# A hybrid encoder block: where two ScalarE bank copies and one VectorE product stand in their queues

## The diff under test

In the first Strassen instance of each half ScalarE's copy C22 moves from behind `ahead(2)`, `ahead(3)` and, for a gate instance, one `silu` to a place behind `ahead(1)`. ScalarE's copy C11 moves from behind the weight copies 3, 4, 5 and 6 to a place behind copy 3. VectorE's `up_open(w, 6)` moves from behind four `block_sum` and one `weight_lo` to a place ahead of them. No instruction is added or taken away.

```diff
@@ instance(n), ScalarE
             if j == 2:
                 ahead(0)
                 ahead(1)
+                take_snap(n, SNAP_C22)
             ahead(2)
             ahead(3)
             if gate:
                 silu(n, 0, 1)
-            take_snap(n, SNAP_C22)
+            if j > 2:
+                take_snap(n, SNAP_C22)
             ahead(4)
...
@@ rest(n), ScalarE
             w = n // N_INST
-            for s in range(3, N_STEP):
+            weight_hi(n, 3)
+            take_snap(n, SNAP_C11)
+            for s in range(4, N_STEP):
                 weight_hi(n, s)
-            take_snap(n, SNAP_C11)
             for kk in range(4):
                 block_hi(w, 4, kk)
...
@@ opening(w), VectorE
             weight_sum(n, 1)
+            up_open(w, 6)
             for kk in range(4):
                 block_sum(w, 4, kk)
             weight_lo(n, 2)
-            up_open(w, 6)
             up_open(w, 7)
```

## The program it belongs to

```python
D_MODEL, SEQ, D_FF = 1024, 1024, 2816

def swiglu(h, w_gate, w_up, w_down):
    return (jax.nn.silu(h @ w_gate) * (h @ w_up)) @ w_down

x = x + 0.5 * swiglu(rms_norm(x, ff1_norm[l]), ff1_w_gate[l], ff1_w_up[l], ff1_w_down[l])
...
x = x + 0.5 * swiglu(rms_norm(x, ff2_norm[l]), ff2_w_gate[l], ff2_w_up[l], ff2_w_down[l])
```

## Where the time went without the edit

| | us |
|---|---|
| median of three runs | 1632.67 |
| lowest and highest | 1632.67, 1633.96 |
| profiled execution, its own time | 1632.67 |
| its span in the profile | 1631.0 |
| TensorE matmul busy (98%) | 1601.4 |
| VectorE busy (67%) | 1095.2 |
| ScalarE busy (44%) | 713.0 |

### One profiled run, no edit

One profiled execution on the slowest core, in us unless ns is written; L12 is line 12 of the kernel. 1 busy time (PEld: TensorE's weight loads), 2 busy tenths in 40 slices (PEclk: granted clock), 3 DMA queues, 4 the chain that ended last, 5 costly groups with the idle time before them and its releaser, 6 DMA issues.

```text
span 1631.0 us, 22013 instructions
## 1 busy us (share of the span) xinstructions
PE 1601.4 (98%) x7540; PEld 1315.0 (81%) x7540; DVE 1095.2 (67%) x1722; ACT 713.0 (44%) x1311; POOL 527.5 (32%) x953
## 2 busy tenths in 40 slices
PE   7999999999999999999999999999999999999998
PEld 5778888888888888788877787788888888888886
DVE  5866667766579886753358767756666666677765
ACT  6443444333334445431557644533334443344452
POOL 4004788777767777432030160000000000000011
PEclk8999999999999999999999999999999999999998
DMA  6346333334488544775430131233333333875443
GB/s 214 116 115 109 113 118 129 129 132 144 161 314 269 137 135 131 256 202 135 91 142 14 40 128 66 91 110 125 127 104 103 104 103 126 314 264 148 123 110 123
DMA packets 151031, 229.01 MB, mean 140 GB/s; under 512 B 18448, under 2 KB 87696, under 8 KB 147344
## 3 DMA queue, kind: packets, MB, share of 16 engines
q1 hardware_dynamic: 147856, 220.04, 42.2%
q0 software_dynamic: 3072, 7.62, 2.4%
HBM read 153.47 MB, written 74.15 MB: 140 GB/s over the span
## 4 chain that ended last, share of the span: by engine, by line
PE 88%; DVE 7%; ACT 2%; issue 1%; POOL 1%; DMA 0%; POOLq 0%; DVEq 0%; SPq 0%; ACTq 0%
PE bank L1133 28%; PE bank L1134 28%; PE bank L1135 28%; DVE hblo L2297 1%; DVE ws_lo L2261 1%; PE bank L1159 1%; PE bank L1298 1%; PE bank L1431 1%; ACT sco L1982 1%; ACT hT_hi L1678 1%; DVE htmp L2208 0%; PE bank L1616 0%; PE bank L1434 0%; POOL ssq L2860 0%; PE bank L1167 0%
## 5 line engine op out<-in xcount | busy, mean ns | idle before, releaser
L1133 PE MATMUL bank<-hbhi,ws_lo 128*128 128x512 f32 x1056 | 414.0, 392 | 8.5 <-DVE ws_lo L2261 4.8
L1134 PE MATMUL bank<-hblo,ws_hi 128*128 128x512 f32 x1056 | 411.9, 390 | 0.0
L1135 PE MATMUL bank<-hbhi,ws_hi 128*128 128x512 f32 x1056 | 411.8, 390 | 0.0
L1133 PEld LDWEIGHTS bank<-hbhi,ws_lo 128*128 128x128 f32 x1056 | 198.7, 188 | 55.4 <-DVE ws_lo L2261 6.4
L2860 POOL TENSOR_TENSOR ssq<-ssq,sqt 128x512 f32<-128x512 f32 x25 | 34.7, 1388 | 642.7 <-ACT sqt L1662 640.6
L1133 PE MATMUL bank<-d_hi,ws_lo 128*128 128x512 f32 x616 | 240.6, 391 | 0.0
L1135 PE MATMUL bank<-d_hi,ws_hi 128*128 128x512 f32 x616 | 239.8, 389 | 0.0
L1134 PE MATMUL bank<-d_lo,ws_hi 128*128 128x512 f32 x616 | 239.7, 389 | 0.0
L1135 PEld LDWEIGHTS bank<-hbhi,ws_hi 128*128 128x128 f32 x1056 | 198.8, 188 | 41.5
L1134 PEld LDWEIGHTS bank<-hblo,ws_hi 128*128 128x128 f32 x1056 | 198.8, 188 | 41.3 <-issue 0.5
L1730 ACT ACTIVATE loc<-bank 128x512 f32<-128x512 f32 x160 | 95.6, 597 | 254.9 <-PE bank L1135 254.9
(11 more groups left out here) (298 smaller groups left out, 2618.0 us busy)
## 6 DMA issues: line engine op xcount, KB each, us to landing
b_scratch<-loc SPq DMA_DIRECT2D x42, 1024.0 KB, 7.4
d_in<-b_scratch SPq DMA_DIRECT2D x154, 256.0 KB, 3.2
raw2a<-in_ff_w_up_dram SPq DMA_DIRECT2D x44, 512.0 KB, 4.9
loc<-in_ff_w_gate_dram SPq DMA_DIRECT2D x36, 512.0 KB, 4.8
xT<-x_scratch SPq DMA_DIRECT2D x12, 1024.0 KB, 6.8
x_scratch<-xT SPq DMA_DIRECT2D x5, 2048.0 KB, 8.2
dw_lo_place<-in_ff_w_down_dram SPq DMA_DIRECT2D x8, 1024.0 KB, 7.6
x_in<-in_x_dram SPq DMA_DIRECT2D x8, 512.0 KB, 6.8
```

The costliest lines, as they stand in the source:

```text
L1133: nc.tensor.matmul(o, wl, rh, start=first, stop=False, skip_group_check=chain)
L1134: nc.tensor.matmul(o, wh, rl, start=False, stop=False, skip_group_check=chain)
L1135: return nc.tensor.matmul(o, wh, rh, start=False, stop=last, skip_group_check=chain)
```

## A guess before measuring

TensorE was taken as the bound where the change acts: four stops, 4.8 us, less perhaps 0.2 us for copy D; the sum was written 1632.67 - 4.7 = 1628.0 us, range 1626.6 to 1630.2 us.

## On the chip

About level: a run takes 0.32% less time than it did.

| | before, us | after, us |
|---|---|---|
| median, 8 runs each | 1633.06 | 1628.08 |
| lowest and highest | 1632.46, 1634.25 | 1627.28, 1628.78 |
| span of the profiled execution | 1631.0 | 1626.3 |

The ratio is 0.9968, with a 95% interval of 0.9960 to 0.9977: 5.0 us faster.

What follows compares the result with a forecast made beforehand.

Steps and rivals of the forecast that it cites:

- 4.8 us less 0.2 us: First Strassen instances: four TensorE stops, two in each half, 4.8 us in all, less perhaps 0.2 us for copy D.
- both stops: TensorE in each half: 0.69 us before product 0, 1.72 us before product 6; the change was to remove both.
- The rival forecast: Product 6 really hangs on VectorE's subtraction; delays cost 2.3 us, up product's gain lost: 1635.0 us; no separate chance given.
- The delay that it charged for: Two copies moved ahead each delay ScalarE's later weight copies by 0.58 us, VectorE passes it on: 2.3 us over both halves.
- The first stop: TensorE's 0.69 us before product 0, waiting for the opening's third up product; product 0 was to start 0.69 us sooner.
- The step that was mis-sized: TensorE's stops before products 0 and 6 taken as 0.69 and 1.72 us, with perhaps 0.2 us off for copy D.
- The step that failed: Behind the first Strassen instances TensorE paces the following ones, so the gain lasts: 4.8 us less perhaps 0.2 us.

## Review

### Why the prediction was right, and where it was off

The forecast was 1628.0 us, down from 1632.67; measured were 1628.08 us, down from 1633.06. Direction, size and place held. Two of its steps were off, and that their errors nearly cancelled was luck. The forecast's own terms, 4.8 us less 0.2 us, make 4.6 us; it took off 4.7 us.

**The main cause.** In the first Strassen instance of each half TensorE's product 6 stood still until ScalarE had copied the PSUM bank that product 6 writes, and that copy (C22) stood in ScalarE's queue behind weight copies and a silu that follow VectorE. With that copy alone moved ahead, each first instance took 20.7 us instead of 22.7, and the kernel 1628.01 us against 1632.69 us. That is 4.0 us of the 5.5 us that the two instances gave back with the whole change. The time of the whole kernel does not show the rest: the whole change took 1628.08 us, and 1628.12 us when it was measured again, no less than C22 alone (4.7 us below the kernel before run beside it with C22 alone, 5.0 and 6.0 us with the whole change, with intervals that overlap).

**The name in the trace.** The trace put both stops down to VectorE's weight subtraction; the forecast went by the code instead and named the up product and copy C22. That step was right: after the change product 6 began at 88.31 us and the named subtraction at 90.24 us, and product 0 also began before the subtraction named for it. The rival forecast, a slower kernel because TensorE really hangs on that subtraction, falls with this. The delay that it charged for, 0.58 us for each weight copy behind a copy moved ahead, did not come either: these weight copies ran at 75.72 and 87.35 us, before at 75.85 and 87.47 us, which is sooner by as much as the opening ended sooner (71.08 against 71.20 us).

**The first stop.** The forecast was that product 0, which waits for the opening's third up product on VectorE, starts sooner once that product moves ahead of the block sums, and that ScalarE's copy of product 0's bank (C11), for which product 2 waits, must then move too. Both held. With up product and C22 moved but C11 left, TensorE stopped at product 2 for the copy and the instance took 20.6 us, no more than 0.1 us better than with C22 alone. With C11 as well it took 20.0 us. So the up product and C11 are one step, worth 0.7 us of the instance in each half. Moved without C22 they were worth nothing: product 6 then stopped for 2.49 us instead of 1.72.

**The step that was mis-sized: the stops' lengths as the trace gives them.** The forecast took 0.69 and 1.72 us from the rows, 2.41 us in each half, less about 0.1 us for copy D, for which product 3 waits. The instances gave back 2.78 and 2.72 us. The idle time in a row counts from the end of the matmul before, which is modelled at 0.39 us from its start, while matmuls in a row start every 0.23 us; 0.39 - 0.23 = 0.16 us of each stop is hidden so. The tile groups (three passes of one weight tile, 0.68 us each when undisturbed) are also slower behind a stop, 0.77, 0.70 and 0.69 us. By the starts of tile groups the two stops of before cost 75.57 - 71.20 - 5 x 0.68 = 0.97 us and 93.93 - 88.53 - 5 x 0.68 = 2.00 us. Copy D cost 0.14 us and a first group slower by 0.09 us, 0.23 us in each half, twice what was allowed for. The Trainium skill, page "TensorE: Matmul & The Clock Gate", section "Part 2: What happens when you issue a matmul", says that the drain of one matmul overlaps the fill of the next, so a lone matmul takes longer than its share of a stream. The trace fits that without proving it: in the kernel after, copy C11, which waited for the last matmul of product 0, began 0.42 us behind that matmul's start (74.68 and 74.26 us), where matmuls in a row start 0.23 us apart; how much of the 0.42 us the signal to ScalarE took, no row shows.

**The step that failed: that the whole gain lasts to the end.** The forecast had TensorE pace everything behind the two instances and the gain untouched. The 5.5 us did not all arrive: in both profiles of the whole change TensorE was granted about half its clock for 3 to 4 us near 675 us, at the mixer's first norm, and lost 1.6 us there, which no profile of before or of a part of the change shows. In the first of them eight one-column matmuls at the very end took 1.05 us instead of 1.87, 0.8 us the other way, which the second did not repeat. 5.5 - 1.6 + 0.8 = 4.7 us, the difference of the spans, 1631.0 and 1626.3 us. In the second, with a span of 1627.9 us, 3.1 us arrived: 5.5 - 1.6 - 0.8, because its opening ended 0.8 us later than before (71.99 against 71.20 us). So the larger stops and the slow stretch made up for each other, and by that luck the forecast's sum came out closer than its terms.

**What stays open.** Whether the change, or its move of up product and C11, causes the slow stretch. A hint and no more: the mean granted clock of a run reached 0.996 in 11 of the 44 runs with a clock on record of kernels in which C11 stays, and in none of 25 in which it moves. And with up product and C11 moved but not C22 the first instances took as long as before (22.75 and 22.71 us), as a queue bound predicts, yet the median was 1634.53 against 1632.69 us; the trace, which is of the fastest of its runs, shows nothing for it.

### What to carry to other kernels

An instruction that is ready can stand behind others in its engine's queue: look for the consumer's stop, list in the code all that it waits for, and ask which of them ended last, since the name that the trace gives can be wrong. Stops in a row on one engine can't be priced one by one: with only the first removed the second grew from 1.72 to 2.49 us and nothing was won, so move the one that is anchored to another engine first. Measure a stop from start to start of the matmuls around it; here the idle times in the rows gave 2.41 us where 2.97 us were lost.

### What the hardware showed that was not expected

Behind a wait of 0.9 us and eight one-column matmuls in the mixer's first norm the granted clock of TensorE stayed at 1.00 in four profiles and fell to its lower level in two, for 3 to 4 us, with the same work behind it; that cost 1.6 us, about as much as the up product and C11 together had won (2 x 0.7 us). Why it fell in these two and not in the others is not shown. The Trainium skill, page "TensorE: Matmul & The Clock Gate", section "Part 1: The HAM clock gate (the "warmup" mystery)", says that the same kernel shows different numbers of slow matmuls from run to run. The start of this kernel agrees: of TensorE's matmuls between 19 and 30 us, 8 have the length that goes with the lower clock, 0.63 us, in one profile of the changed kernel, and 10 in the other.
